# Output units of a retention head deferred by one head and placed between the pieces of the next head's core

### What is the reference?

```python
def retention_mixer(h, S0, pos, chunk_len, w_in, gn_g, w_out):
    q, k, v, g = jnp.split(h @ w_in, [D_MODEL, 2 * D_MODEL, 2 * D_MODEL + RET_V], axis=-1)
    q = rope(q.reshape(B, L, RET_HEADS, RET_DK), pos) * (RET_DK ** -0.5)
    k = rope(k.reshape(B, L, RET_HEADS, RET_DK), pos)
    ...
    S_fin, o = lax.scan(lambda S, qkv: retention_chunk(S, qkv[0], qkv[1], qkv[2], log_gamma), ...)
    mu = jnp.mean(o, axis=-1, keepdims=True)
    var = jnp.mean(jnp.square(o - mu), axis=-1, keepdims=True)
    o = ((o - mu) * lax.rsqrt(var + EPS)).reshape(B, L, RET_V) * gn_g.astype(jnp.float32)
    o = (jax.nn.silu(g.astype(jnp.float32)) * o).astype(h.dtype)
    return o @ w_out, S_fin
```

### Which lines change?

The 8 output units of a head are put off: they run in the next head, one after each of eight pieces of its core (`beside(n)`), on all of TensorE, ScalarE and VectorE. After its own transposes a head goes straight on to the next head's input units; the output units of the last head follow after the loop, alone. The order of weight loads follows the new order of units. Banks 4 to 7 are given out anew for scores, rows and states, the waits between the engines are adjusted, and the core's first transposes now wait until all 12 input units are taken (before: the first 8).

```diff
@@ sync engine: order of the weight loads
+            ret_in_loads(RET, 0)
+            with sp.Fori(1, HEADS) as hd:
+                ret_in_loads(RET + 20 * hd - 8, hd)
+                ret_out_loads(RET + 20 * hd + 4, hd - 1)
+            ret_out_loads(RET + 20 * HEADS - 8, HEADS - 1)
...
@@ scalar engine
+                def split_ahead(a):
+                    if a < 12 or first_head or (a >= 20 and not last_head):
+                        split_hi(act, u0 + a, q0 + a // 4, a % 4, KD)
+                    else:
+                        split_hi(act, u0 + a, q0 + a // 4, a % 4, 4)
+                def beside(n):
+                    if not first_head:
+                        split_ahead(14 + n)
...
+                values(0)
+                values(1)
+                beside(0)
+                values(2)
+                values(3)
+                beside(1)
+                values(4)
...
+                beside(6)
+                beside(7)
                 for f in range(4):
                     act.wait_ge(ogt_ready, 8 * hd + 2 * f + 2)
                     nc.scalar.copy(ogh[:, f, :], ogt[:, f % 2, :]).then_inc(ogh_ready, 1)
...
@@ vector engine
+                def beside(n):
+                    if not first_head:
+                        split_ahead(14 + n)
+                        take_h(u0 + 12 + n, n, n, 1.0, None)
...
+                keys(0)
+                keys(1)
+                beside(0)
+                keys(2)
+                keys(3)
+                beside(1)
+                keys(4)
...
+                beside(5)
+                beside(6)
                 for c in range(2):
                     dve.wait_ge(sn_done, 2 * hd + c + 1)
...
+                beside(7)
                 dve.wait_ge(rope_pmul, 4 * hd + 4)
                 for f in range(4):
...
-                for s in range(KD):
-                    a = 14 + s
-                    split_lo(dve, u0 + a, None, a % 4, 4 if a < 20 else KD)
-                    take_h(u0 + 12 + s, s, s, 1.0, G_FFN2 if last_head else None)
...
@@ tensor engine
+                def beside(n):
+                    if not first_head:
+                        unit(u0 + 12 + n, n, 4, ogh, ogl, (lambda k: pe.wait_ge(og_ready, 4 * hd + k - 3)) if n == 0 else None)
...
-                pe.wait_ge(taken, u0 + 8)
+                pe.wait_ge(taken, u0 + 12)
                 pe.wait_ge(rope_dve, 2 * hd + 2)
                 pe.wait_ge(rope_pool, 2 * hd + 2)
...
+                values_keys(0)
+                values_keys(1)
+                beside(0)
+                values_keys(2)
+                values_keys(3)
+                beside(1)
+                values_keys(4)
+                scores(0)
+                scores(1)
+                beside(2)
+                scores(2)
+                scores(3)
+                scores(4)
+                beside(3)
+                for i in range(3):
+                    rows(i)
+                beside(4)
+                rows(3)
...
+                beside(5)
                 for c in range(2):
                     pe.wait_ge(otok_ready, TT * hd + 2 + c)
                     for t in range(4):
...
+                beside(6)
...
+                beside(7)
                 pe.wait_ge(on_ready, TT * hd + TT)
                 for f in range(4):
...
-                for s in range(KD):
-                    unit(u0 + 12 + s, s, 4, ogh, ogl,
-                         (lambda k: pe.wait_ge(og_ready, 4 * hd + k + 1)) if s == 0 else None)
...
+            for s in range(KD):
+                unit(RET + 20 * HEADS - 8 + s, s, 4, ogh, ogl,
+                     (lambda k: pe.wait_ge(og_ready, 4 * (HEADS - 1) + k + 1)) if s == 0 else None)
```

More of the change, by code:

```diff
@@ L57 @@
 STOFF = [0, 512, 896, 1152]
-O_BANK = [5, 6, 7, 4, 5]
+S_BANK_RET = [5, 7, 4, 6, 5]
+O_BANK = [7, 4, 6, 5, 7]
+SP_BANK, SN_BANK = (4, 6), (5, 7)
 GN_STEPS = 2 * TT + 3 + 3 * 3
@@ L394, in _, with ret_in_loads, ret_out_loads @@
             ret_out = A["ret_w_out"][0].rearrange("(h k p) (j n) -> h j p k n", p=P, k=4, n=P)
-            with sp.Fori(0, HEADS) as hd:
+            def ret_in_loads(u0, hd):
                 tiles = [c0 + w * hd + c for c0, w in ((0, 2), (KD, 2), (2 * KD, 4), (4 * KD, 4)) for c in range(w)]
                 for s, j in enumerate(tiles):
-                    load(RET + 20 * hd + s, s, ret_in[j], KD)
+                    load(u0 + s, s, ret_in[j], KD)
+            def ret_out_loads(u0, hd):
                 for j in range(KD):
-                    load(RET + 20 * hd + 12 + j, j, ret_out[hd, j], 4)
+                    load(u0 + j, j, ret_out[hd, j], 4)
+            ret_in_loads(RET, 0)
[3 more added lines that the diff above has]
+            ret_out_loads(RET + 20 * HEADS - 8, HEADS - 1)
             ffn(A["ffn2_w_in"][0], A["ffn2_w_out"][0], "ffn2_0")
@@ L521, in _, with head, values @@
             ffn("ffn1_0", G_MIX)
[L523 to L528, removed]
+            def head(hd, first_head=False, last_head=False):
+                u0 = RET if first_head else RET + 20 * hd - 8
+                q0 = u0 // 4 if first_head else RET // 4 + 5 * hd - 2
+                def split_ahead(a):
[6 more added lines that the diff above has]
+                        split_ahead(14 + n)
+                def values(t):
@@ L529, in head, with gate_silu, rows @@
                     act.wait_ge(vt_done, TT * hd + t + 1)
                     nc.scalar.copy(vtok[0:ROWS[t], t, :], ps[0:ROWS[t], 4 + t % 2, :]).then_inc(vtok_ready, 1)
-                act.wait_ge(taken, u0 + 12)
-                for f in range(4):
+                def gate_silu(f):
+                    act.wait_ge(taken, u0 + 12)
                     nc.scalar.activation(gT[:, f, :], gT[:, f, :], ACT.Silu).then_inc(gT_ready, 1)
-                for t in range(TT):
+                def rows(t):
@@ L536, in head @@
                     act.wait_ge(o_done, TT * hd + t + 1)
                     nc.scalar.copy(otok[0:ROWS[t], t, :], ps[0:ROWS[t], O_BANK[t], :]).then_inc(otok_ready, 1)
+                for s in range(12):
+                    split_ahead(s + 2)
+                values(0)
[5 more added lines that the diff above has]
+                values(4)
+                gate_silu(0)
+                gate_silu(1)
+                beside(2)
@@ L538, in head @@
+                gate_silu(2)
+                gate_silu(3)
+                beside(3)
+                for t in range(3):
+                    rows(t)
+                beside(4)
+                for t in range(3, TT):
+                    rows(t)
+                beside(5)
                 for c in range(2):
                     act.wait_ge(sp_done, 2 * hd + c + 1)
-                    nc.scalar.copy(sp_out[:, c, :], ps[:, 6 + c, :]).then_inc(sp_copied, 1)
+                    nc.scalar.copy(sp_out[:, c, :], ps[:, SP_BANK[c], :]).then_inc(sp_copied, 1)
@@ L543, in head @@
                     nc.scalar.copy(ogh[:, f, :], ogt[:, f % 2, :]).then_inc(ogh_ready, 1)
-                for s in range(KD):
-                    a = 14 + s
[L546 to L555, removed]
+            head(0, first_head=True)
+            with act.Fori(1, HEADS - 1) as hd:
+                head(hd)
+            head(HEADS - 1, last_head=True)
+            for s in range(KD):
+                u = RET + 20 * HEADS - 8 + s
+                split_hi(act, u + 2, (u + 2) // 4, (u + 2) % 4, 4 if s < KD - 2 else KD)
+                act.wait_ge(taken, u + 1)
+                x_tile(s, G_FFN2)
+            act.wait_ge(sp_stored, 16 * HEADS)
             ffn("ffn2_0", G_KV)
@@ L738, in head, with split_ahead @@
             def head(hd, first_head=False, last_head=False):
-                u0 = RET + 20 * hd
+                u0 = RET if first_head else RET + 20 * hd - 8
+                def split_ahead(a):
+                    split_lo(dve, u0 + a, None, a % 4, KD if a < 12 or first_head or (a >= 20 and not last_head) else 4)
+                def beside(n):
+                    if not first_head:
+                        split_ahead(14 + n)
+                        take_h(u0 + 12 + n, n, n, 1.0, None)
                 def scaled(out, s, factor):
@@ L744, in head @@
                 for s in range(12):
-                    a = s + 2
-                    split_lo(dve, u0 + a, None, a % 4, KD if a < 12 else 4)
+                    split_ahead(s + 2)
+                    if not first_head and s == 0:
+                        dve.wait_ge(og_ready, 4 * hd)
                     if first_head and s == 0:
@@ L769, in head, with keys @@
                         scaled(gT[:, s - 8, :], s, 1.0)
-                for t in range(TT):
+                def keys(t):
                     dve.wait_ge(kt_done, TT * hd + t + 1)
@@ L774, in head, with decayed, row_stats @@
                         .then_inc(ktok_ready, 1)
-                dve.wait_ge(head_in, 32 * (hd + 1))
-                for t in range(4):
+                def decayed(t):
                     dve.wait_ge(s_done, TT * hd + t + 1)
```

(97 more changed lines are left out.)

### Where does the old version spend its time?

One profiled execution on the slowest core, in us unless ns is written; L12 is line 12 of the kernel. 1 busy time (PEld: TensorE's weight loads), 2 busy tenths in 40 slices (PEclk: granted clock), 3 DMA queues, 4 the chain that ended last, 5 costly groups with the idle time before them and its releaser, 6 DMA issues.

```text
span 2732.9 us, 44535 instructions
## 1 busy us (share of the span) xinstructions
PE 2616.4 (96%) x18665; PEld 2484.6 (91%) x18665; DVE 1077.6 (39%) x1593; ACT 671.6 (25%) x918; POOL 382.5 (14%) x329
## 2 busy tenths in 40 slices
PE   6999999999999999999999999999998999999996
PEld 5999999979696968999999999999996579999996
DVE  4332334444444445332334433323344544332333
ACT  2221222221212122221222232212223422221220
POOL 3110113101010103100113111001130012100112
PEclk9999999999999999999999999999999999999998
DMA  4232232222222213232233332322322222232230
GB/s 118 84 101 62 85 95 79 62 81 66 76 72 66 79 38 90 80 107 63 85 93 91 115 95 85 104 59 85 95 88 71 79 67 70 84 102 65 84 90 35
DMA packets 392551, 221.74 MB, mean 81 GB/s; under 512 B 8016, under 2 KB 384432, under 8 KB 392416
## 3 DMA queue, kind: packets, MB, share of 16 engines
q1 hardware_dynamic: 387120, 202.82, 25.7%
q0 software_dynamic: 5296, 16.94, 1.9%
HBM read 206.01 MB, written 13.71 MB: 80 GB/s over the span
## 4 chain that ended last, share of the span: by engine, by line
PE 90%; DVE 5%; ACT 2%; issue 1%; DMA 1%; SPq 0%; POOL 0%; DVEq 0%; ACTq 0%; POOLq 0%
PE ps L1173 82%; PE ps L1303 1%; PE ps L1316 1%; PE ps L1400 1%; DVE wl L458 1%; PE ps L1291 1%; DVE xl L658 1%; PE ps L1444 1%; DVE sc L931 0%; ACT wh L453 0%; DVE rt L824 0%; DMA raw<-in_ffn_w_in 0%; ACT ogh L543 0%; ACT xh L489 0%; ACT sc L595 0%
## 5 line engine op out<-in xcount | busy, mean ns | idle before, releaser
L458 DVE TENSOR_TENSOR wl<-raw,wh 128x1024 fp32r<-128x1024 f32 (+3 forms) x352 | 457.4, 1299 | 1339.0 <-ACT wh L453 1339.0
L1173 PE MATMUL ps<-xh,wl 128*128 128x288 f32 x4096 | 881.1, 297 | 12.8 <-DVE xl L658 8.6
L1173 PE MATMUL ps<-xh,wh 128*128 128x288 f32 x4096 | 876.5, 296 | 0.0
L1173 PE MATMUL ps<-xl,wh 128*128 128x288 f32 x4096 | 876.4, 296 | 0.0
L453 ACT CAST wh<-raw 128x1024 fp32r<-128x1024 f32 (+3 forms) x352 | 375.8, 1068 | 1250.6 <-PE ps L1173 1249.4
L1173 PEld LDWEIGHTS ps<-xh,wl 128*128 128x128 f32 x4096 | 661.9, 190 | 15.5 <-issue 11.2
L1173 PEld LDWEIGHTS ps<-xl,wh 128*128 128x128 f32 x4096 | 661.3, 189 | 0.0
L1173 PEld LDWEIGHTS ps<-xh,wh 128*128 128x128 f32 x4096 | 661.2, 189 | 0.0
L1052 POOL TENSOR_TENSOR rsilu<-silu,rstd 128x576 f32<-128x576 f32 x88 | 125.8, 1429 | 1290.9 <-ACT silu L500 1290.9
L1173 PE MATMUL ps<-actl,wh 128*128 128x288 f32 x1408 | 300.7, 294 | 0.0
L1173 PE MATMUL ps<-acth,wl 128*128 128x288 f32 x1408 | 300.1, 294 | 0.0
(11 more groups left out here) (208 smaller groups left out, 1613.7 us busy)
## 6 DMA issues: line engine op xcount, KB each, us to landing
raw<-in_ffn_w_in SPq DMA_DIRECT2D x176, 512.0 KB, 3.8
raw<-in_ffn_w_out SPq DMA_DIRECT2D x32, 768.0 KB, 4.8
raw<-in_ret_w_in SPq DMA_DIRECT2D x48, 512.0 KB, 3.8
raw<-in_ffn_w_out SPq DMA_DIRECT2D x32, 640.0 KB, 4.3
raw<-in_ret_w_out SPq DMA_DIRECT2D x32, 256.0 KB, 2.7
raw<-in_fox_w_kvf SPq DMA_DIRECT2D x16, 512.0 KB, 4.1
raw<-in_fox_w_q SPq DMA_DIRECT2D x8, 512.0 KB, 4.2
bias<-cum_scratch SPq DMA_DIRECT2D x16, 256.0 KB, 3.2
```

The source lines that it names most:

```text
L458: nc.vector.tensor_tensor(wl[:, s % SPLIT, 0:kt, :], raw[:, s, 0:kt, :], wh[:, s % SPLIT, 0:kt, :].bitcast(F32), ALU.subtract).then_inc(lo ...
L1173: mm = nc.tensor.matmul(out[:, a:z], w, x[:, a:z], start=start and n == 0, stop=stop and n == len(terms) - 1)
```

### What were the times without the change?

| what | value |
|---|---|
| time, median of 3 runs | 2737.77 us (2733.39 to 2738.3) |
| time of the profiled execution | 2734.45 us |
| span of its profile | 2732.9 us |
| TensorE (PE) busy | 2616.4 us (96%) |
| VectorE (DVE) busy | 1077.6 us (39%) |
| ScalarE (ACT) busy | 671.6 us (25%) |
| mean granted TensorE clock | 0.987 |
| chain that ended last | PE 90%, DVE 5%, ACT 2% |

### Faster or slower?

Run time went up by 0.52%.

The changed kernel takes 2749.93 us (median of 5 runs, 2745.73 to 2751.75) beside 2737.05 us for the kernel before (5 runs): a ratio of 1.0052, 95% interval 1.0039 to 1.0066. It is slower by half a per cent, about 13 us. The profiled execution took 2751.75 us, its span is 2750.2 us, and the mean granted clock of TensorE is 0.982 (0.987 before).

What follows compares the result with a forecast made beforehand. The prediction took TensorE to bound the retention heads, with only idle time and clock to win. It set 13 us won against 20 us given back, took off another 6 us for clock dips: 2738 us, no change, range 2722 to 2750.

Steps and rivals of the forecast that it cites:

- Waits that go: TensorE's waits before the output units and for keys in the core: 3.9 us and about 6 us won.
- The core's start: Core waits for input unit 12: some 2 us idle in heads 1 to 3, about 3 us in head 0, 9 us.
- The keys: Between the transposes, keys queue behind a split and a take on VectorE: about 1.5 us in three heads, 4.5 us.
- The last transposes: Eighth output unit's split and take run ahead of the gated result: wait grows about 2.3 us in three heads, 7 us.
- The step that failed first: TensorE's clock: 3 us won after head 0's end, another 6 us taken off since further dips may go.
- The sum: Over the retention heads: 13 us won, 20 us given back, another 6 us off for clock dips: 2738 us.
- The way in which I said the forecast might fail: Solid units between the core's thin pieces keep the clock full, splits hide better: about 2722 us; chance of faster 0.3.

### Why was the forecast wrong?

I forecast 2738 us, no change, with a range of 2722 to 2750 us, and the kernel was slower by 0.52% (0.39 to 0.66%), 2749.93 beside 2737.05 us: just inside the range, at its slow end. (The terms as I wrote them add up to 2739 us.)

The main cause of the outcome: the new order makes TensorE wait at points where it did not wait before, and the clock falls with it. In the retention stage idle time grew by 9.3 us (29.5 to 38.8) and busy time, for the same work, by 4.6 us (553.9 to 558.5, granted clock 0.98 to 0.96). Two of the new waits are each worth most of the loss: with the wait for all twelve input units at the start of each core put back to eight the kernel took 2735.92 us beside 2735.57 us before, that is, the whole loss was gone; with TensorE's loop over the heads written out, so that no branch stands between heads, it took 2739.75 us. Which of the two is the larger the intervals do not settle.

Point by point:

- Waits that go. I counted 3.9 us for the gated result's low half (`ogl`) before the output units and about 6 us for the keys in the core. The traces have 5.1 us (the gaps before the output units of heads 0 to 2) and 8.6 us. Right in kind, a little low.
- The core's start, where the core now waits until VectorE has taken the twelfth input unit. I worked out 9 us from two half weight splits and the take (0.53 + 0.65 + 0.75 us, and a full split in head 0); it is 10.3 us, 2.4 us in heads 1 to 3 and 3.1 us in head 0. Right, a little low: a half split takes 0.63 and 0.69 us.
- The keys, which now queue on VectorE behind a split and a take of an output unit: 4.5 us forecast, 4.2 us measured. Right.
- The last transposes: I forecast 7 us more; it is 4.6 us more (7.2 to 11.8). Right in kind, too high: the wait grew by 1.4 to 1.7 us in each of heads 1 to 3 where I had 2.3. The last head's split is only half a tile, which I had overlooked.
- The step that failed first is the clock. I credited 3 us for the dip after head 0 and took off another 6 us because further dips might go. Head 0's dip did shrink, but the ends of heads 1 and 2, with 7.5 and 6.6 us idle in 19 us, went from 0.91 to 0.64 and 0.73, and the stage's busy time rose by 4.6 us. The core's start fell too, to 0.89 over 16 us in head 1, and back at a wait for eight units it was 1.00. I had just put more idle time into these heads than I took out, and then let the clock improve without a row that says so. With three causes of waiting taken away together (the loop written out, the wait back at eight units, the eighth output unit's split and take behind the gated results) TensorE was at 1.2 GHz for 14 us of the stage in place of 44 us, and the kernel took 2724.24 us: the clock follows waits and not the shape of the pieces.
- The step that was missing is the loop's branch on TensorE. It took 3.3 and 3.7 us before as well, most of it behind queued matmuls; only 2.6 us showed. The deferred output units were that cover. With the branch right behind the head's last wait, 7.1 us show. Writing the loop out gave the changed kernel 10 us (ratio 1.0052 to 1.0014) and the kernel before only 2.5 us (0.9991).
- The sum. Waits alone, without branch and clock: 19.1 us come and 14.1 us go (with 0.4 us for the state update), so 5 us slower, where I had 10. Branch: 4.5 us. Busy time: 4.6 us where I had 9 us won by the clock; I estimate it as 7.6 us lost to the clock (half of the busy time at 1.2 GHz, which went from 19.3 to 34.5 us) less 3 us that is not explained. Together 14 us, which is what the stage grew by.

The way in which I said the forecast might fail was solid units that keep the clock full and end near 2722 us. The kernel with all three waits out of it comes close, 2724.24 us, a ratio of 0.9961 (0.9947 to 0.9976) to the kernel before, but that is luck in part: I had set that number for the change as it stood. Of the 13.4 us by which its stage is shorter than before, 7.9 us are idle time (29.5 to 21.5) and 5.5 us busy time. The loop written out makes the kernel before about 2.5 us faster by itself, so some 8 us are left for the new order with the other two edits.

### What carries over to other kernels?

When work is moved away from a place, ask what it covered there: these output units hid most of a branch of 3.3 to 3.7 us and let two other engines catch up behind queued matmuls. After such a move look at each wait of the critical engine for work of lower urgency that now stands ahead of it in another engine's program order, and widen no wait beyond the data that the next instruction reads; one number in one wait was worth 13 us here. Do not credit a better clock to a change that adds idle time: count the waits first, look where they stand, and let the clock follow them.

### What did the runs show of the hardware?

A taken branch of TensorE's loop over a whole head took 3.3 to 5.2 us, with one packet of instruction queue q8 in each, and 0.08 us when it fell through. In the changed kernel, where the branch ran beside the loads of the next head's state and mask (0.61 and 0.56 MB on the software queue), it took 5.2 and 4.0 us, in the kernel before 3.3 and 3.7 us. The difference lies ahead of the packet: it started 2.8 and 1.6 us after the branch, in the kernel before 1.0 us, and from its start to the branch's end it was 2.3 to 2.7 us in all four. Whether those loads held it up was not tried.

Some idle gaps cost more than themselves, and it depends on where they stand. Putting the wait back to eight units removed 7.9 us of idle time and another 6.1 us of busy time for the same matmuls; writing the loop out removed 7.6 us of idle time and only 0.8 us of busy time. Both together with the eighth unit's split and take behind the gated results removed 17.3 us of idle time (38.8 to 21.5) and 10.1 us of busy time (558.5 to 548.4). The sum of idle time does not set the clock: with 29.5 us idle in the kernel before TensorE was at 1.2 GHz for 20 us of the stage, with 31.2 us idle and the loop written out in the changed kernel for 38 us. The Trainium skill, "TensorE: Matmul & The Clock Gate", section "A second HAM failure mode: psum-queue depth-cycling", describes, for another kernel, a clock that swings between its two levels because TensorE pauses often for a short time between groups of matmuls. The traces agree: just before the clock fell at the end of head 1 in the kernel before, TensorE had paused for 0.2, 0.4 and 1.5 us between transposes, and no gap was longer.
